# Two-block transformer on one core: ScalarE's order around the conv slabs, the first query, and the residual scaling

**Trace summary.** One profiled execution on the slowest core, in us unless ns is written; L12 is line 12 of the kernel. 1 busy time (PEld: TensorE's weight loads), 2 busy tenths in 40 slices (PEclk: granted clock), 3 DMA queues, 4 the chain that ended last, 5 costly groups with the idle time before them and its releaser, 6 DMA issues.

```text
span 2381.4 us, 25486 instructions
## 1 busy us (share of the span) xinstructions
PE 2264.1 (95%) x9824; PEld 1763.5 (74%) x9824; DVE 1154.4 (48%) x1443; ACT 721.4 (30%) x907; POOL 29.5 (1%) x60
## 2 busy tenths in 40 slices
PE   6999999999899999999989999999899887999996
PEld 4868687786588888678868888877668865878875
DVE  7645353535677233344543323367577755422424
ACT  3221121213333122222233312245554324322311
POOL 0000000000000000000000000000000000000000
PEclk7999999999999999999999999999799999999998
DMA  7132322223376222222222232222101001232221
GB/s 308 71 120 88 119 88 87 102 70 119 107 286 243 104 88 89 88 88 88 88 82 95 88 105 89 88 104 89 36 18 36 19 21 68 88 106 89 88 96 45
DMA packets 32748, 231.88 MB, mean 97 GB/s; under 512 B 3760, under 2 KB 4016, under 8 KB 5552
## 3 DMA queue, kind: packets, MB, share of 16 engines
q1 hardware_dynamic: 23904, 171.98, 20.4%
q0 software_dynamic: 6912, 50.33, 5.5%
q10 hardware_dynamic: 1872, 8.73, 1.0%
HBM read 228.93 MB, written 2.10 MB: 97 GB/s over the span
## 4 chain that ended last, share of the span: by engine, by line
PE 89%; DVE 7%; ACT 2%; issue 1%; DMA 1%; DVEq 0%; POOL 0%; ACTq 0%; POOLq 0%
PE PS L470 26%; PE PS L471 25%; PE PS L472 25%; PE PS L593 3%; PE PS L584 2%; PE PS L819 1%; DVE rv L1587 1%; PE PS L934 1%; PE PS L847 1%; DVE cv L1940 1%; PE PS L946 1%; DMA ada_raw<-ada 1%; DVE w_lo L1484 1%; PE PS L945 1%; PE PS L779 1%
## 5 line engine op out<-in xcount | busy, mean ns | idle before, releaser
L1484 DVE TENSOR_TENSOR w_lo<-raw,w_hi 128x2048 fp32r<-128x2048 f32 x162 | 371.0, 2290 | 684.0 <-ACT w_hi L1058 683.9
L470 PE MATMUL PS<-act_hi,w_hi 128*128 128x512 f32 x1632 | 656.4, 402 | 40.7 <-DVE act_lo L1497 23.4
L471 PE MATMUL PS<-act_lo,w_hi 128*128 128x512 f32 x1632 | 649.5, 398 | 0.0
L472 PE MATMUL PS<-act_hi,w_lo 128*128 128x512 f32 x1632 | 648.9, 398 | 0.0
L1058 ACT ACTIVATE w_hi<-raw 128x2048 fp32r<-128x2048 f32 x162 | 310.1, 1915 | 1104.2 <-PE PS L472 1095.1
L470 PEld LDWEIGHTS PS<-act_hi,w_hi 128*128 128x128 f32 x1632 | 309.3, 190 | 123.7 <-issue 36.1
L471 PEld LDWEIGHTS PS<-act_lo,w_hi 128*128 128x128 f32 x1632 | 309.4, 190 | 76.3 <-issue 2.2
L472 PEld LDWEIGHTS PS<-act_hi,w_lo 128*128 128x128 f32 x1632 | 308.9, 189 | 75.9
L470 PE MATMUL PS<-hid_hi,w_hi 128*128 128x512 f32 (+1 forms) x672 | 266.1, 396 | 0.9 <-ACT sg L1445 0.9
L472 PE MATMUL PS<-hid_hi,w_lo 128*128 128x512 f32 (+1 forms) x672 | 265.5, 395 | 0.0
L471 PE MATMUL PS<-hid_lo,w_hi 128*128 128x512 f32 (+1 forms) x672 | 265.5, 395 | 0.0
(11 more groups left out here) (358 smaller groups left out, 2274.2 us busy)
## 6 DMA issues: line engine op xcount, KB each, us to landing
raw<-slabs SPq DMA_DIRECT2D x162, 1024.0 KB, 4.7
ada_raw<-ada POOLq DMA_DIRECT2D x44, 1024.0 KB, 5.1
early_raw<-ada POOLq DMA_DIRECT2D x4, 1024.0 KB, 21.3
toep<-decay ACTq DMA_DIRECT2D x5, 768.0 KB, 4.2
x<-x_t ACTq DMA_DIRECT2D x1, 2048.0 KB, 9.7
out_t<-x SPq DMA_DIRECT2D x4, 512.0 KB, 2.6
rs<-ctx_t ACTq DMA_DIRECT2D x1, 1024.0 KB, 14.2
con<-consts ACTq DMA_DIRECT2D x1, 642.0 KB, 3.8
```

The source lines that it names most:

```text
L470: pe.matmul(o, w[0], a[0], start=first, stop=False)
L471: pe.matmul(o, w[0], a[1], start=False, stop=False)
L472: return pe.matmul(o, w[1], a[0], start=False, stop=last)
L1484: dve.tensor_tensor(w_lo[:, k % 2, :], raw[:, k % 2, :], w_hi[:, k % 2, :].bitcast(F32), ALU.subtract).then_inc(w_lo_done, 1)
```

**Starting point.**

| what | value |
|---|---|
| median of 3 runs | 2381.33 us |
| the profiled execution | 2383.04 us, span 2381.4 us |
| PE busy | 2264.1 us (95%) |
| DVE busy | 1154.4 us (48%) |
| ACT busy | 721.4 us (30%) |
| granted TensorE clock, whole span | 0.976 |
| 1600-1670 us (conv slabs): PE, DVE, ACT busy | 70.00, 53.91, 38.35 us |
| 1670-1700 us (squares, values, first query): PE, DVE, ACT busy; clock | 22.55, 17.14, 14.45 us; 0.72 |
| 1830-1900 us (levels): PE, DVE, ACT busy | 61.47, 58.71, 25.07 us |
| 1930-1990 us (output projection): PE, DVE, ACT busy | 46.71, 27.90, 16.96 us |

**Computes.**

```python
h = rms_norm_2(x, mix_pre_norm)
gq, gk, gv, gg, ga, gb, cq, ckv, kr = split(h @ w_in)
# gated delta group: 4 heads of 128
qkv = silu(causal_depthwise_conv(concat(gq, gk, gv), conv_w))      # 12 tiles of 128 features
q, k = l2_norm(q) * 128 ** -0.5, l2_norm(k)
beta = sigmoid(gb); log_a = -exp(a_log) * softplus(ga + dt_bias)   # g = cumsum(log_a) in chunks
t_inv = solve(eye + tril(k_beta @ k.T * decay), eye)               # doubling levels in the kernel
o_gdn = rms_norm_2(delta_rule(q, k, v, t_inv, g), out_norm) * silu(gg)
# latent attention group: 8 heads, 64 + 32 dims for q and k, 64 for v
q = rms_norm_2(cq, q_norm) @ w_q_up;  k_nope, v = split(rms_norm_2(ckv, kv_norm) @ w_kv_up)
q_rope, k_rope = apply_rope(q_rope), apply_rope(kr)
o_mla = softmax(mask(q @ k.T * 96 ** -0.5)) @ v
mixed = concat(o_gdn, o_mla) @ w_out
x = x + rms_norm_2(mixed, mix_post_norm)                           # x is already final_norm scaled
f = square(relu(rms_norm_2(x, ffn_pre_norm) @ w_up)) @ w_down
x = x + rms_norm_2(f, ffn_post_norm)
```

**Patch.** The three parts are independent of each other. In ScalarE's list the rounding of a slab and the two first taps now come ahead of the silus of the two tiles before, and the eight squares are split into two lots of four, one slab after the silus that they need. TensorE projects the first query and key ahead of the values; ScalarE copies the query and key ahead of the values, the values go into other PSUM banks, the query's buffer is laid over `cqr`, and VectorE turns the L2 roots around after the first head's row maxima. The reciprocal of the residual's norm (four pieces before, one now) and the eight scalings of `x` leave VectorE's last eight doubling levels for the output projection.

```diff
@@ -185,7 +185,7 @@
                     mc_hi = sb("mc_hi", [P, 3, T], F32R, mla)
                     mc_lo = sb("mc_lo", [P, 3, T], F32R, mla)
                     mstd = sb("mstd", [P, 2, T], F32, mla)
-                    qh = cv[:, 2:4, :]
+                    qh = cqr[:, 0:2, :]
                     kh = sb("kh", [P, 2, T], F32, mla)
                     mv = sb("mv", [P, TT, MH * MV], F32, mla)
                     pr2 = sb("pr2", [P, 2, T], F32, mla)
@@ -391,7 +391,7 @@
         MSQ = (mstd[:, 0, :], std[:, :], mstd[:, 1, :])
         L2SQ = [mstd[:, 0, :], mstd[:, 1, :]] + [mv[:, t, :] for t in range(TT)] + [pr2[:, 0, :], pr2[:, 1, :]]
         MO = (sq[:, 0, :], sq[:, 1, :], std[:, :], normed[:, 0, :])
-        BANK_MV = (4, 5, 7, 3)
+        BANK_MV = (3, 4, 5, 7)
         BANK_F = (4, 5, 6, 7, 2, 3, 4, 5)
 
         mod_at = lambda layer, part: (layer * 6 + part) * KT
@@ -458,7 +458,7 @@
                 for b in range(2):
                     pool.memset(in_halves(kh, b)[:, :, 0:P // 2], 0.0).then_inc(masks_set, 1)
                     pool.tensor_scalar(in_halves(kh, b)[:, :, P // 2:P], same, NEG, None, ALU.mult).then_inc(masks_set, 1)
-                pool.wait_ge(silu2_done, 4 + NCONV)
+                pool.wait_ge(mc_lo_done, 3)
                 for b in range(2):
                     pool.memset(in_halves(qh, b)[:, :, P // 2:P], 0.0).then_inc(masks_set, 1)
                     pool.tensor_copy(in_halves(qh, b)[:, :, 0:P // 2], same).then_inc(masks_set, 1)
@@ -781,14 +781,6 @@
                 pe.wait_ge(mc_lo_done, 3)
                 mc = lambda k: (mc_hi[:, k, :], mc_lo[:, k, :])
 
-                pe.wait_ge(w_lo_done, n + 10)
-                pe.wait_ge(mstd_done, 2)
-                pe.wait_ge(cvin_done, 4 + NCONV)
-                for t in range(TT):
-                    mm = product(bank(BANK_MV[t]), (mc_hi[:, 2, t * P:(t + 1) * P], mc_lo[:, 2, t * P:(t + 1) * P]),
-                                 wcols(n + 9, MH * NOPE, MH * (NOPE + MV)), True, True)
-                    mm.then_inc(mv_ready, 1)
-
                 def project(h):
 
                     if h:
@@ -810,18 +802,27 @@
                     pe.wait_ge(qr_done, h + 1)
                     pe.wait_ge(kn_done, h + 1)
                     if h == 0:
-                        pe.wait_ge(kv_copied, TT + 2)
+                        pe.wait_ge(kv_copied, 2)
                         pe.wait_ge(masks_set, 8)
                     for t in range(TT):
                         if h:
                             pe.wait_ge(exp_done, 4 * (h - 1) + t + 1)
+                        elif t:
+                            pe.wait_ge(kv_copied, 2 + t)
                         w = (t + 1) * P
                         pe.matmul(PS[:, 2 + t, 0:w], qh[0:QK + TT, h % 2, t * P:w], kh[0:QK + TT, h % 2, 0:w], start=True,
                                   stop=True).then_inc(ms_ready, 1)
 
+                pe.wait_ge(w_lo_done, n + 10)
                 project(0)
+                pe.wait_ge(mstd_done, 2)
+                pe.wait_ge(cvin_done, 4 + NCONV)
+                for t in range(TT):
+                    mm = product(bank(BANK_MV[t]), (mc_hi[:, 2, t * P:(t + 1) * P], mc_lo[:, 2, t * P:(t + 1) * P]),
+                                 wcols(n + 9, MH * NOPE, MH * (NOPE + MV)), True, True)
+                    mm.then_inc(mv_ready, 1)
+                attend(0)
                 pe.wait_ge(ssd_done, 1)
-                attend(0)
 
                 def transposed(h):
 
@@ -839,7 +840,7 @@
 
                     pe.wait_ge(prt_done, 4 * h + 4)
                     if h == 0:
-                        pe.wait_ge(krope_done, 1)
+                        pe.wait_ge(kv_copied, 2 + TT)
                     elif h % 2 == 0:
                         pe.wait_ge(mo_done, h // 2)
                     r0 = MV * (h % 2)
@@ -1276,42 +1277,48 @@
                     act.wait_ge(mc_ready, k + 1)
                     act.activation(mc_hi[:, k, :], cqr[:, k, :], ACT.Copy).then_inc(mc_hi_done, 1)
 
-                for i in range(3):
-                    for j in range(2):
-                        after_static(n + 2 + 2 * i + j)
-                        for m in range(2):
-                            c = 2 * j + m
-                            t = 4 * i + c
-                            act.wait_ge(cvin_done, 4 + t + 1)
-                            act.wait_ge(silu2_done, t + 1)
-                            act.activation(cv[:, c, :], cvin[:, c, 0:T], ACT.Copy, scale=tap0(t)).then_inc(tap0_done, 1)
-                        if (i, j) == (0, 0):
-                            rank_roots()
-                            decay_logs()
-                        if (i, j) == (1, 0):
-                            rank_hi(0)
-                            rank_hi(1)
-                        if (i, j) == (1, 1):
-                            rank_hi(2)
-                    for c in range(4):
-                        t = 4 * i + c
-                        act.wait_ge(conv2_done, 4 + t + 1)
-                        act.activation(qkv[:, t, :], cv[:, c, :], ACT.Silu).then_inc(silu2_done, 1)
-                    if i == 1:
+                def conv_silu(t):
+
+                    act.wait_ge(conv2_done, 4 + t + 1)
+                    act.activation(qkv[:, t, :], cv[:, t % 4, :], ACT.Silu).then_inc(silu2_done, 1)
+
+                def l2_square(t):
+
+                    act.wait_ge(silu2_done, 4 + t + 1)
+                    act.activation(L2SQ[t], qkv[:, t, :], ACT.Square).then_inc(qsq_ready, 1)
+
+                for t in range(0, NCONV, 2):
+                    after_static(n + 2 + t // 2)
+                    for m in range(2):
+                        act.wait_ge(cvin_done, 4 + t + m + 1)
+                        act.wait_ge(silu2_done, t + m + 1)
+                        act.activation(cv[:, (t + m) % 4, :], cvin[:, (t + m) % 4, 0:T], ACT.Copy,
+                                       scale=tap0(t + m)).then_inc(tap0_done, 1)
+                    if t:
+                        conv_silu(t - 2)
+                        conv_silu(t - 1)
+                    if t == 0:
+                        rank_roots()
+                        decay_logs()
+                    elif t == 4:
+                        rank_hi(0)
+                        rank_hi(1)
+                    elif t == 6:
+                        rank_hi(2)
                         act.wait_ge(ab_turned, 1)
-                        act.wait_ge(silu2_done, 4 + 2 * GH)
-                        for t in range(2 * GH):
-                            act.activation(L2SQ[t], qkv[:, t, :], ACT.Square).then_inc(qsq_ready, 1)
-
+                        for k in range(GH):
+                            l2_square(k)
+                    elif t == 8:
+                        for k in range(GH, 2 * GH):
+                            l2_square(k)
+                conv_silu(NCONV - 2)
+                conv_silu(NCONV - 1)
+                act.wait_ge(krope_done, 1)
+                for b in range(2):
+                    act.activation(kh[64:96, b, :], krope[64:96, :], ACT.Copy).then_inc(kv_copied, 1)
                 act.wait_ge(qsq_used, 2 * GH)
                 act.activation(ssqk[:, :, :], PS[:, 6, 0:TT * 2 * GH].rearrange("p (c t) -> p c t", c=TT), ACT.Sqrt,
                                bias=eps[:, 0:1]).then_inc(ssd_done, 1)
-                for t in range(TT):
-                    act.wait_ge(mv_ready, t + 1)
-                    act.activation(mv[:, t, :], bank(BANK_MV[t]), ACT.Copy).then_inc(kv_copied, 1)
-                act.wait_ge(krope_done, 1)
-                for b in range(2):
-                    act.activation(kh[64:96, b, :], krope[64:96, :], ACT.Copy).then_inc(kv_copied, 1)
 
                 def head_parts(h):
 
@@ -1340,8 +1347,11 @@
                     act.activation(prt[:, 0:t + 1, t * P:(t + 1) * P],
                                    PS[:, BANK_T[t], 0:(t + 1) * P].rearrange("p (k q) -> p k q", q=P), ACT.Copy).then_inc(prt_done, 1)
 
+                head_parts(0)
+                for t in range(TT):
+                    act.wait_ge(mv_ready, t + 1)
+                    act.activation(mv[:, t, :], bank(BANK_MV[t]), ACT.Copy).then_inc(kv_copied, 1)
                 act.wait_ge(silu2_done, 4 + NCONV)
-                head_parts(0)
                 act.wait_ge(cols_done, 2)
                 act.activation(cols[:, EG, :, :], cols[:, GCOL, :, :], ACT.Exp).then_inc(soft2, 1)
                 for h in range(MH + 1):
@@ -1956,12 +1966,6 @@
                         dve.tensor_copy(cols[:, GCOL, :, :],
                                         PS[:, 6, 64:64 + TT * GH].rearrange("p (c h) -> p c h", c=TT)).then_inc(cols_done, 1)
 
-                dve.wait_ge(ssd_done, 1)
-                link(dve.reciprocal(ssqk[:, :, :], ssqk[:, :, :]))
-                link(dve.tensor_scalar(rowsrc[:, :, 2 * GH:3 * GH], ssqk[:, :, 0:GH], float(P) ** -0.5, None, ALU.mult))
-                link(dve.tensor_copy(cols[:, RK, :, :], ssqk[:, :, GH:2 * GH]))
```

(22 more changed lines are left out.)

**Outcome.** New time over old: 0.9935, so faster.

The changed kernel took 2365.59 us (median of 7 runs, 2364.76 to 2374.32) against 2381.50 us before (7 runs); the ratio is 0.9935, with a 95% interval of 0.9922 to 0.9949. The forecast was 2372.6 us with a range from 2368 to 2378: the direction was right, but the time lies outside the range, and the gain is 15.9 us where 8.7 were forecast. The profiled execution has a span of 2363.6 us, 17.8 less than before; 1.5 us of that is the profiled execution before, which at 2383.04 us was slower than the median. Of the seven executions after, six took 2364.76 to 2366.34 us at a mean granted clock of 0.978, and one took 2374.32 us at 0.975.

A forecast was written before the change was run, and what follows sets the result against it. The prediction took TensorE to bound the kernel nearly everywhere, with gains only where it waits inside the second mixer. Its terms, 3.8 + 2.4 + 2.5 = 8.7 us saved, gave 2372.6 us, range 2368 to 2378.

The forecast's parts named there:

- The conv wait: Second mixer's conv: with the rounding first, the 64 matmuls start about 3.8 us earlier; about 1 us of waiting stays.
- the 13.68 us that the chain shows for the 64: Second mixer, 64 one-column matmuls: 13.68 us from their start at 1676.66 to their end at 1690.34.
- The first query: Second mixer, ahead of attention: with the query first, rope and copies run under the value products; 2.4 us saved.
- The levels: Delta rule's doubling levels: four pairs of scalings and four reciprocals leave VectorE there; an estimated 2.5 us saved.
- The output projection takes the moved work for nothing: Output projection: moved work falls into VectorE's idle time, 10.41 us ahead of one subtraction, and costs nothing.
- The strongest case for a slower kernel: Moved work (about 9 us) delays output projection slab subtractions, value copies use up the query's gain: about 2387 us.
- nothing later takes the gain back: After the three savings: nothing later in the kernel takes back their sum of 8.7 us.

**Why the prediction was right in its direction and wrong in its size.**

The main cause of the outcome: at three places in the second mixer TensorE waited less, and the stretches there got shorter by 9.8 us in the profile (3.9 us ahead of the 64 one-column matmuls that sum the squares for the L2 norms, 2.4 ahead of the first attention scores, 3.5 in the delta rule's doubling levels). Because the first of these waits went, TensorE also kept its full clock into the 64 matmuls behind it, worth 3.5 us more (13.55 to 10.04 us). With 20 matmuls that nobody reads put into this wait in the kernel before, and nothing else changed, the 64 took 10.41 us instead of 13.55; with the wait put back into the changed kernel by a later signal they took 13.16 us instead of 10.04. Both show that the idle time ahead of the 64 sets how much of them runs at the full clock.

- **The conv wait: right, at its own length.** The prediction said that VectorE's slab subtraction waits 3.87 us for a rounding that stands behind silus and squares, that this holds up the copy of the decays, and that the 64 matmuls would start 3.8 us earlier with 1 us of waiting left. The wait fell from 4.94 to 1.02 us. With ScalarE's order alone the kernel took 2372.6 us against 2382.08.
- **The step that failed: each removed wait was priced at its own length, with all matmuls behind it at the speed of before.** The prediction carried the 13.68 us that the chain shows for the 64 over as a constant. They ran at half clock, 0.51, after 4.94 us of idling; after 1.02 us of idling the first 16 took 122 ns each instead of 215. ScalarE's order was thus worth 3.9 + 3.5 = 7.4 us up to the first product, not 3.8. The Trainium skill, in "TensorE: Matmul & The Clock Gate", section "What's actually happening", says that the throttled state is the default and that activity releases the throttle. For the wait the trace agrees: filled, it was followed by 0.67 over the 64, idle by 0.51. For the 64 themselves it does not: the clock fell to half while TensorE worked through them without a gap.
- **The first query: the wait right, its clock missed.** 2.4 us were forecast from rope and copies running under the value products. From the first product to the first scores it is 6.89 us instead of 9.31, so 2.4 us. But the value products now stand where TensorE used to wait 2.51 us for the rope, and the scores behind them took 2.32 us instead of 3.44. From the first scores on, attention took 71.03, 70.96 and 70.95 us in the three measured kernels that project the query first, and 72.44, 72.25 and 72.45 in the three that project it behind the values: 1.4 us more that the forecast had not counted. It is TensorE's speed: its busy time there fell from 64.7 to 63.0 us, with 0.98 granted instead of 0.95. The roots moved behind the first head's maxima, and the second head's wait went from 2.3 to 2.9 us, which did not take it back.
- **The levels: right mechanism, term too small.** 2.5 us were estimated for taking the reciprocal and the scalings out of the last eight levels, by discounting TensorE's 5.6 us of waits for masks. The levels fell from 76.38 to 72.87 us, 3.5 us; with the scaling put back into the changed kernel they took 76.48. TensorE's waits for masks fell by 1.5 us (5.6 to 4.1), its waits for VectorE's copies right behind the levels by another 1.3 (3.9 to 2.6): the scalings held those copies too, and the prediction looked at the masks alone.
- **The output projection takes the moved work for nothing: right.** VectorE still idled 6.78 us ahead of a subtraction there, and from the first copy behind the levels to the last sum of the projection TensorE idled 14.3 to 14.5 us, with the work there or without. The strongest case for a slower kernel, that this work delays the slabs, did not happen.
- **What is left.** The profiles differ by 17.8 us; the three waits, the squares and attention make 14.7. The stretch behind the levels is 1.9 us shorter at the same idle time, by TensorE's speed (0.96 granted instead of 0.94). The prediction said that nothing later takes the gain back; over the kernels measured, the same 353 matmuls made that stretch 83.28 to 89.82 us long. In the changed kernel this falls well (83.48 us), before the change less so (85.33); no part of the change was aimed at it. The last 1.2 us were ahead of the mixer, where nothing was changed.

What stays open is why the clock falls behind one wait of 1.9 us and not behind a like one, and so where it falls in a given kernel. In the profile of the kernel with the filled wait 3.1 us were saved at the 64 matmuls, and the levels, which it does not touch, lost 3.3 again; that execution was the slowest of ten, and the gain of the median was 1.15 us. With the scaling alone put back, the changed kernel took 2375.85 us, 10.3 more, of which the profile shows 3.6 in the levels and 6.3 behind them. So a gain by the clock can be lost where the clock falls later, and the part of the gain that lies behind the levels is not shown to belong to any part of the change.

**What to carry to other kernels.**

A wait of TensorE can cost more than its length: look at the granted clock of the work behind it, and price the matmuls there at both speeds that the trace shows (here 122 and 215 ns for a one-column matmul, behind 1.02 and 4.94 us of idling). Put work that TensorE has to do anyway, here the value products, into a wait that can't be removed. Before a part of a change is judged by the kernel's time, compare the same stretches in both traces, and split each into TensorE's busy and idle time; the clock moved a stretch with the same matmuls by up to 6.5 us, so that the kernel times of the parts do not add up.

**What was not expected of the hardware.**

The clock fell to half while TensorE worked through one-column matmuls without a wait: after the change the first 48 ran at 0.80 on average, and the last 16, behind them without a gap, at 0.50. In all six traces the last 16 took 3.55 us, whatever stood ahead of the 64. A busy share of 100% is no sign of a full clock. Nor did the clock fall in the idle wait itself: it was still 1.00 over the 4.94 us before the change, and 0.53 over the first 16 matmuls behind them.

How much of an execution runs at half clock also differs between executions of one kernel: ten with the wait filled ran from 2375.25 to 2383.03 us, the two near 2375.5 at a mean granted clock of 0.977 and the other eight at 0.974 to 0.976. The Trainium skill, in the page "TensorE: Matmul & The Clock Gate", section "What's actually happening", has the point at which the clock changes vary from run to run of one kernel. This spread fits that, though mean clocks do not show the points.
